# One layer of forgetting attention on eight cores: row maxima and sums joined by per-partition scalars, a remainder moved to GpSimd, the first input pieces on other queues

## The chip, the cores and the metric

The kernel runs on all 8 cores of one Trainium2 chip. Each core computes 128 of the 1,024 tokens of the output; no core talks to another. The metric is the device time in microseconds (us) of the slowest core; lower is better. The kernel before took 295.35 us, the median of three runs (294.42 to 295.95).

## The reference

The model has one layer here (DEPTH is 1), so only the forgetting-attention branch runs. In short:

```python
h = rmsnorm(x, ln_pre)                              # x: 1024 tokens x 1024
q, k, v, z, fl = split(h @ w_in)                    # 16 heads of 64; fl: 16 columns
cum = cumsum(log_sigmoid(fl + b_f))
logits = q @ k.T / 8 + cum[t] - cum[s]              # causal
o = softmax(logits) @ v
y = (o * silu(z)) @ w_out
x1 = x + rmsnorm(y, ln_post)
out = x1 + (p @ ple_w_proj) * sigmoid(x1 @ ple_w_gate + ple_b_gate)
```

p is the per-layer embedding input (1,024 tokens x 256).

## The kernel before

**Precision.** Every float32 operand of a matmul is split into two parts: a rounded "high" part (written by ScalarE, a copy into the type float32r) and a "remainder", the value minus its high part (a subtraction, on VectorE or GpSimd). Each product is then three matmuls: high by high, remainder by high, high by remainder. So every input, weight and intermediate passes two conversions before TensorE can use it. The weights come in "units" of 128 x 1024, loaded by SyncE (`load_unit`, L449), split by ScalarE (`split_hi`, L778) and then by VectorE (L936) or GpSimd (L537).

**The stages.** First V (and the forget columns) for all tokens, in three chunks of heads (`v_chunk`, L593): each chunk runs over 8 blocks of 128 input features (k) and 8 tiles of 128 tokens, one PSUM bank per tile. Between chunks the banks are drained by ScalarE (even tiles, L822 and L823) and VectorE (odd tiles); ScalarE squares the rows of x for the norm (L804) ahead of those drains. Then Q and the gate Z of the core's own tokens; then the eight pairs of heads; then the output projection Y, the embedding product E, the second norm, the gate G, and the end. The order of the work after V is one list, `ORDER`, written out by hand; every engine goes through the whole list and does what is its own.

**A pair of heads.** A pair has 128 query rows per head. The keys are in two halves. For the early half each head has its logits in one step (j = 0 and 1); for the late half only 64 rows of each head have valid keys, so both heads share one step (`LATE`, j = 2): rows 0 to 63 are head 0, rows 64 to 127 head 1. Per pair: TensorE makes the logits (L692, L699); GpSimd adds the causal mask to the bias rows (L561); VectorE adds the bias and takes the minimum of the negated logits (L1059), into `nmax` and `late_top`; then the step `top` joins the two halves' extremes: a copy of the second head's late value to rows 0 to 63 (L1066), one tensor-with-tensor minimum of 64 x 2 elements (L1068), and two copies back to the late layout (L1071). Only then can ScalarE take the exponentials (L891), which add up their rows as they go. TensorE turns the probabilities (L716, L719), ScalarE and VectorE split them (L900, L904; L1085, L1087), TensorE weighs V with them (L738), VectorE folds the result (L1093), TensorE sums it (L745), VectorE gates it (L1103), TensorE turns the pair (L749). The step `sums` joins the row sums as `top` joins the maxima: a copy (L1076), one 64 x 2 tensor-with-tensor addition (L1078), a reciprocal (L1080). In between TensorE is given "fill" work, the K projection of the next pair (L661) or the first products of Y, so that it need not wait; K is drained by VectorE, ScalarE and VectorE (L1049, L866, L1051).

**The embedding input.** p arrives late, is copied to its high part by ScalarE (L862), and its remainder is made by VectorE (L1040, 128 x 256), right behind the gate of a head in the last pair. TensorE needs it for E, after Y.

**The start.** ScalarE's queue loads the norm weights `g_pre` (4 KB, L784), and then the first two pieces of the first input block, 256 tokens each (L786). SyncE's queue loads the first weight columns (L469), the third piece of that input block, 512 tokens (L470), the rest of the first weights (L471), and then everything else (L474, L449, L467). ScalarE scales and rounds each piece (L792), VectorE makes the remainder (L953), and TensorE starts on the first tiles. Until then TensorE multiplies ones by ones (L605): 13 such products after the constants are set, 5 more once the first weight columns have landed. In the profile each of these products is two matmul passes.

```python
WARM_UP = (13, 5)
FIRST_PARTS = (slice(0, 2 * P), slice(2 * P, 4 * P), slice(4 * P, T))
for n, first in zip(WARM_UP, ((const_set, 1), (w0_in, 16))):   # TensorE
    pe.wait_ge(*first)
    for _ in range(n):
        mm(ps[:, TT - 1, 0:P], ones[:], ones[:], start=True, stop=True)
```

Of the kernel before, what the change touches and what calls it, by code (L numbers as in the profile page):

```python
# [49 lines left out]
WARM_UP = (13, 5)  # L50
# [56 lines left out]
LATE = 2  # L107
# [21 lines left out]
def order():  # L129
# [4 lines left out]
    out, at = [], 0  # L134
# [74 lines left out]
    out += [("p_hi",)]  # L209
    split(("G", 0, 0))  # L210
    out += [("reduce", pr, j) for j in range(STEPS)] + [("top", pr)] + [("exp", pr, j) for j in TURN_SEQ]
    out += [("o_sum", h0 - 1), ("gate", h0 - 1), ("p_lo",)]
# [32 lines left out]
def build(nc, x_t, x_n, xq, xq_t, p_t, mask, w_units, f_bias, g_pre, g_post, b_gate, scratch, rstd_row, out):  # L245
    with ExitStack() as ctx:
# [159 lines left out]
        def _(sp):  # L406
# [63 lines left out]
            sp.dma_start(v[:, 0, FIRST_PARTS[2]], x_t[0, :, FIRST_PARTS[2]]).then_inc(x0_in[2], 16)  # L470
# [60 lines left out]
        def _(pool):  # L531
# [21 lines left out]
            for what, *a in ORDER:  # L553
                if what in ("split", "lo"):
                    split_lo(a[0])
                elif what == "mask":
# [4 lines left out]
                    tt(cb_part[j], cb_part[j], mask_sb[:, half(j // LATE)], ALU.add).then_inc(cb_masked, 1)  # L561
                elif what == "v_split":
                    h = a[0]
                    pool.wait_ge(vs_hi, h + 1)
                    tt(vs[:, h % 2, :, 1, :], v[:, :, h * HD:(h + 1) * HD], f32(vs[:, h % 2, :, 0, :]),  # L565
                       ALU.subtract).then_inc(vs_lo, 1)

        @block.tensor
        def _(pe):
# [31 lines left out]

            for n, first in zip(WARM_UP, ((const_set, 1), (w0_in, 16))):
                pe.wait_ge(*first)
                for _ in range(n):
                    mm(ps[:, TT - 1, 0:P], ones[:], ones[:], start=True, stop=True)  # L605
# [165 lines left out]
        def _(act):  # L771
# [11 lines left out]

            act.dma_start(g_pre_sb[:], g_pre).then_inc(g_pre_in, 16)  # L784
            for part, landed in zip(FIRST_PARTS[:2], x0_in):
                act.dma_start(v[:, 0, part], x_t[0, :, part]).then_inc(landed, 16)  # L786
# [56 lines left out]
            for what, *a in ORDER:  # L843
# [41 lines left out]
                elif what == "exp":  # L885
                    pr, j = a
                    act.wait_ge(top_set, 4 * pr + (4 if j == LATE else 2))
# [42 lines left out]
        def _(dve):  # L930
# [93 lines left out]
            for what, *a in ORDER:  # L1024
# [13 lines left out]
                elif what == "p_lo":  # L1038
                    dve.wait_ge(p_hi, 1)
                    tt(p_sp[1], p_raw, f32(p_sp[0]), ALU.subtract).then_inc(p_lo, 1)  # L1040
# [21 lines left out]
                elif what == "top":  # L1062
                    pr = a[0]
                    pair = slice(2 * pr, 2 * pr + 2)
                    dve.wait_ge(logits_set, STEPS * (pr + 1))
                    nc.vector.tensor_copy(late_top[side[0], pr, 1:2], late_top[side[1], pr, 0:1]).then_inc(top_set, 1)  # L1066
                    dve.wait_ge(top_set, 4 * pr + 1)
                    tt(nmax[side[0], pair], nmax[side[0], pair], late_top[side[0], pr], ALU.min).then_inc(top_set, 1)  # L1068
                    dve.wait_ge(top_set, 4 * pr + 2)
                    for r in range(2):  # L1070
                        nc.vector.tensor_copy(late_max[side[r], pr:pr + 1], nmax[side[0], 2 * pr + r:2 * pr + r + 1]).then_inc(top_set, 1)  # L1071
                elif what == "sums":
# [4 lines left out]
                    dve.wait_ge(sum_set, 2 * pr + 1)  # L1077
                    tt(rsum[side[0], pair], rsum[side[0], pair], late_sum[side[0], pr], ALU.add).then_inc(sum_set, 1)  # L1078
                    dve.wait_ge(sum_set, 2 * pr + 2)
# [146 lines left out]
```

## Time and profile before

| what | value |
|---|---|
| time, median of 3 runs (lowest, highest) | 295.35 us (294.42, 295.95) |
| the profiled execution's own time | 294.46 us |
| its span, core 0, the slowest | 292.6 us |
| spans of the 8 cores | 290.4 to 292.6 us |
| TensorE busy | 283.4 us of 292.6 |
| VectorE, ScalarE, GpSimd busy | 164.5, 150.5, 128.4 us |

The span runs from the first to the last instruction of a core; the time of an execution is a little longer than the span of its slowest core. In the rows below, PE is TensorE, PEld its weight loads, DVE VectorE, ACT ScalarE, POOL GpSimd, SP SyncE; a name with a q (SPq) is an engine's issuing of DMAs. L and a number is a line of the kernel. `out<-in` names what is written and read, and x2 that two such instructions are shown as one. In brackets stands how long the engine had been idle before, and what ended that.

### The profile page before, as it was taken

How to read it: one execution, taken by the hardware profiler on the slowest of the kernel's cores; microseconds unless marked ns; L12 is line 12 of the kernel's file. 1: busy time of each engine (PE TensorE's matmuls, PEld its weight loads, DVE VectorE, ACT ScalarE, POOL GpSimd, SP SyncE). 2: the span in 40 equal slices, each digit the busy share in tenths (PEclk: the TensorE clock that was granted, in tenths of full speed). 3: DMA queues.
4: the chain of work that ended last, by engine and by line, in shares of the span. 5: the costliest groups of instructions: out<-in, count | busy, mean ns of one | idle time of the engine just before them, and what ended most of it. 6: DMA issues, size and time to landing. Idle time of an engine off the chain costs nothing.

```text
span 292.6 us, 4251 instructions; the slowest of 8 cores (290.4 to 292.6 us)
## 1 busy us (share of the span) xinstructions
PE 283.4 (97%) x1588; PEld 247.5 (85%) x1588; DVE 164.5 (56%) x298; ACT 150.5 (51%) x263; POOL 128.4 (44%) x81
## 2 busy tenths in 40 slices
PE   7899999999999999999999999999999998998994
PEld 7899989999999988888787878788787876877684
DVE  1648220285730266664576675765666566684774
ACT  2745450965511386835544728363544545785481
POOL 2000000048300333764186693937386499697200
PEclk9999999999999999999999999999999999999999
DMA  7999379206648238833407052132614428859401
GB/s 121 315 313 319 120 232 309 98 0 184 211 133 255 74 136 261 267 91 138 113 2 243 9 163 92 72 111 74 177 40 107 106 80 259 279 125 337 164 0 72
DMA packets 19094, 45.37 MB, mean 155 GB/s; under 512 B 2161, under 2 KB 6129, under 8 KB 19074
## 3 DMA queue, kind: packets, MB, share of 16 engines
q1 hardware_dynamic: 18642, 44.84, 49.1%
q10 hardware_dynamic: 432, 0.27, 0.7%
q8 instruction: 12, 0.20, 0.3%
q14 instruction: 8, 0.07, 0.1%
HBM read 44.51 MB, written 0.59 MB: 154 GB/s over the span
## 4 chain that ended last, share of the span: by engine, by line
PE 77%; DMA 7%; DVE 6%; ACT 4%; SPq 2%; POOL 2%; issue 1%; DVEq 0%
PE ps L661 42%; PE ps L593 21%; PE ps L738 4%; DMA v<-x_t 4%; DMA wraw<-w_units 3%; PE ps L692 2%; PE ps L719 2%; PE ps L699 2%; SPq L474 2%; POOL lc L561 1%; ACT lc L891 1%; ACT lc L804 1%; DVE xl_split L953 1%; PE ps L716 1%; DVE lc L1059 1%
## 5 line engine op out<-in xcount | busy, mean ns | idle before, releaser
L661 PE MATMUL ps<-xh,wsp_split 128*128 128x512 f32 x224 | 79.1, 408 | 0.0
L661 PEld LDWEIGHTS ps<-xh,wsp_split 128*128 128x128 f32 x224 | 42.2, 188 | 8.5
L593 PE MATMUL ps<-wsp_split,xh 128*128 128x336 f32 (+2 forms) x192 | 45.3, 320 | 0.8 <-DVE xl_split L953 0.8
L661 PE MATMUL ps<-xl_split,wsp_split 128*128 128x512 f32 x112 | 43.9, 392 | 0.0
L537 POOL TENSOR_TENSOR pt<-wraw,pt 128x768 fp32r<-128x768 f32 (+1 forms) x2 | 6.0, 3001 | 68.6 <-ACT pt L778 68.6
L561 POOL TENSOR_TENSOR lc<-lc,mask_sb 128x512 f32<-128x512 f32 x24 | 34.5, 1464 | 0.2 <-DMA lc<-scratch 0.2
L593 PEld LDWEIGHTS ps<-wsp_split,xh 128*128 128x128 f32 x192 | 33.2, 188 | 1.3 <-DVE xl_split L953 0.8
L537 POOL TENSOR_TENSOR wsp_split<-wsp,wsp_split 128x1024 fp32r<-128x1024 f32 x7 | 16.7, 2386 | 32.5 <-ACT wsp_split L778 32.5
L593 PE MATMUL ps<-wsp_split,xl_split 128*128 128x336 f32 (+2 forms) x96 | 30.7, 320 | 0.0
L1051 DVE TENSOR_TENSOR kt__split<-kw,kt__split 128x512 fp32r<-128x512 f32 x16 | 17.2, 1075 | 13.7 <-ACT kt__split L866 13.7
L891 ACT ACTIVATE lc<-lc,nmax 128x512 f32<-128x512 f32 x16 | 11.5, 716 | 24.7 <-DVE nmax L1068 24.7
L565 POOL TENSOR_TENSOR vs<-v,vs 128x512 fp32r<-128x512 f32 x16 | 20.7, 1297 | 7.2 <-ACT vs L875 7.2
L661 PEld LDWEIGHTS ps<-xl_split,wsp_split 128*128 128x128 f32 x112 | 21.2, 189 | 3.1
L1059 DVE CUSTOM_DVE_ANT_0 lc<-ps,lc 128x512 f32<-128x512 f32 x24 | 15.4, 689 | 9.1 <-PE ps L692 9.1
L593 PEld LDWEIGHTS ps<-wsp_split,xl_split 128*128 128x128 f32 x96 | 18.0, 188 | 0.0
L866 ACT ACTIVATE kt__split<-kw 128x512 fp32r<-128x512 f32 x16 | 10.1, 629 | 13.5 <-DVE kw L1049 13.4
L953 DVE SCALAR_TENSOR_TENSOR xl_split<-v,g_pre_sb,xh 128x512 fp32r<-128x512 f32 (+2 forms) x13 | 11.0, 871 | 9.9 <-ACT xh L798 4.9
L593 PE MATMUL ps<-vs,xh 128*128 128x320 f32 (+1 forms) x64 | 15.3, 324 | 0.6 <-ACT v L823 0.6
L1049 DVE TENSOR_TENSOR kw<-ps,rstd_b 128x512 f32<-128x512 f32 x16 | 11.0, 687 | 8.5 <-PE ps L661 8.5
L593 PE MATMUL ps<-pt,xh 128*128 128x336 f32 (+1 forms) x64 | 15.8, 329 | 0.0
L904 ACT ACTIVATE pt<-ps 128x416 fp32r<-128x416 f32 x16 | 8.2, 513 | 13.1 <-PE ps L719 13.1
L593 PE MATMUL ps<-kt__split,xh 128*128 128x336 f32 (+1 forms) x64 | 14.4, 312 | 0.0
(203 smaller groups left out, 633.0 us busy)
## 6 DMA issues: line engine op xcount, KB each, us to landing
wraw<-w_units SPq DMA_DIRECT2D x14, 512.0 KB, 5.5
lc<-x_n SPq DMA_DIRECT2D x8, 512.0 KB, 10.2
lc<-scratch SPq DMA_DIRECT2D x16, 256.0 KB, 4.4
wsp<-w_units SPq DMA_DIRECT2D x8, 512.0 KB, 3.8
xl<-w_units SPq DMA_DIRECT2D x7, 512.0 KB, 7.2
lc<-w_units SPq DMA_DIRECT2D x6, 512.0 KB, 5.4
v<-x_t SPq DMA_DIRECT2D x4, 512.0 KB, 12.6
lc<-scratch SPq DMA_DIRECT2D x16, 128.0 KB, 4.0
```

Source lines behind the costliest of these rows:

```text
L537: tt(w_split(u, 1), w_raw(u), f32(w_split(u, 0)), ALU.subtract).then_inc(w_lo_pool, 1)
L561: tt(cb_part[j], cb_part[j], mask_sb[:, half(j // LATE)], ALU.add).then_inc(cb_masked, 1)
L565: tt(vs[:, h % 2, :, 1, :], v[:, :, h * HD:(h + 1) * HD], f32(vs[:, h % 2, :, 0, :]), ALU.subtract).then_inc(vs_lo, 1)
L593: m = mm(ps[:, t, 0:w], (xh, xl)[S_HALF[e]][:, k, t * P:(t + 1) * P], w_split(u, M_HALF[e])[:, k % 2 * w:(k % 2 + 1) * w], start=(k == 0 a ...
L661: i = mm(to, lhs, rhs, start=(first and e == 0 and (kind != "G" or h == 1)), stop=(last and e == MMS - 1))
L738: m = mm(ps[:, OB[h], 0:2 * P].rearrange("p (h q) -> p h q", h=2)[:, :, 0:valid(key)], vs[:, h % 2, key].rearrange("p h d -> p (h d)"), pr ...
L866: A(kt_[:, pr % 2, 0, half(n)], kw[:], ACT.Copy).then_inc(k_hi, 1)
L891: A(lp_part[j], lp_part[j], ACT.Exp, scale=-1.0, bias=top, accum_out=total).then_inc(probs_set, 1)
L953: stt(out=xl[:, k, tokens], in0=v[:, k, tokens], scalar=g_pre_sb[:, k:k + 1], in1=f32(xh[:, k, tokens]), op0=ALU.mult, op1=ALU.subtract).t ...
L1049: tt(kw[:], ps[:, (A_BANK, B_BANK)[n]], rstd_b[:, half(n)], ALU.mult).then_inc(k_whole, 1)
L1051: tt(kt_[:, pr % 2, 1, half(n)], kw[:], f32(kt_[:, pr % 2, 0, half(n)]), ALU.subtract).then_inc(k_lo, 1)
L1059: nc.vector.tensor_tensor_reduce(out=lp_part[j], in0=ps[:, SB + j], in1=cb_part[j], scale=-SCALE, scalar=BIG, op0=ALU.add, op1=ALU.min, ac ...
```

## The change

Four edits. The two joins, `top` and `sums`, no longer use one tensor-with-tensor instruction of 64 x 2 elements; they use two tensor-with-scalar instructions of 64 x 1, the second operand being a per-partition scalar read from memory (the counts of the semaphores follow). The remainder of the embedding input is made by GpSimd instead of VectorE, two steps earlier in the order: between the remainders of two weight units. The first input piece becomes ScalarE's first load, ahead of `g_pre`; the second piece goes to SyncE's queue, ahead of the third. And the warm-up is 8 products, then 2 after the first weight columns have landed, then 3 after the first input piece has landed.

```diff
-WARM_UP = (13, 5)
+WARM_UP = (8, 2, 3)
...
-    out += [("p_hi",)]
+    out += [("p_hi",), ("p_lo",)]
     split(("G", 0, 0))
...
-    out += [("o_sum", h0 - 1), ("gate", h0 - 1), ("p_lo",)]
+    out += [("o_sum", h0 - 1), ("gate", h0 - 1)]
...
             sp.dma_start(w_raw(0)[:, FIRST_COLS], w_units[0, :, FIRST_COLS]).then_inc(w0_in, 16)
-            sp.dma_start(v[:, 0, FIRST_PARTS[2]], x_t[0, :, FIRST_PARTS[2]]).then_inc(x0_in[2], 16)
+            for part, landed in zip(FIRST_PARTS[1:], x0_in[1:]):
+                sp.dma_start(v[:, 0, part], x_t[0, :, part]).then_inc(landed, 16)
...
+                elif what == "p_lo":
+                    pool.wait_ge(p_hi, 1)
+                    tt(p_sp[1], p_raw, f32(p_sp[0]), ALU.subtract).then_inc(p_lo, 1)
...
-            for n, first in zip(WARM_UP, ((const_set, 1), (w0_in, 16))):
+            for n, first in zip(WARM_UP, ((const_set, 1), (w0_in, 16), (x0_in[0], 16))):
...
+            act.dma_start(v[:, 0, FIRST_PARTS[0]], x_t[0, :, FIRST_PARTS[0]]).then_inc(x0_in[0], 16)
             act.dma_start(g_pre_sb[:], g_pre).then_inc(g_pre_in, 16)
-            for part, landed in zip(FIRST_PARTS[:2], x0_in):
-                act.dma_start(v[:, 0, part], x_t[0, :, part]).then_inc(landed, 16)
...
-                elif what == "p_lo":
-                    dve.wait_ge(p_hi, 1)
-                    tt(p_sp[1], p_raw, f32(p_sp[0]), ALU.subtract).then_inc(p_lo, 1)
...
                     nc.vector.tensor_copy(late_top[side[0], pr, 1:2], late_top[side[1], pr, 0:1]).then_inc(top_set, 1)
-                    dve.wait_ge(top_set, 4 * pr + 1)
-                    tt(nmax[side[0], pair], nmax[side[0], pair], late_top[side[0], pr], ALU.min).then_inc(top_set, 1)
-                    dve.wait_ge(top_set, 4 * pr + 2)
+                    dve.wait_ge(top_set, 5 * pr + 1)
+                    for r in range(2):
+                        head_top = nmax[side[0], 2 * pr + r:2 * pr + r + 1]
+                        ts(head_top, head_top, late_top[side[0], pr, r:r + 1], None, ALU.min).then_inc(top_set, 1)
+                    dve.wait_ge(top_set, 5 * pr + 3)
...
-                    dve.wait_ge(sum_set, 2 * pr + 1)
-                    tt(rsum[side[0], pair], rsum[side[0], pair], late_sum[side[0], pr], ALU.add).then_inc(sum_set, 1)
-                    dve.wait_ge(sum_set, 2 * pr + 2)
+                    dve.wait_ge(sum_set, 3 * pr + 1)
+                    for r in range(2):
+                        head_sum = rsum[side[0], 2 * pr + r:2 * pr + r + 1]
+                        ts(head_sum, head_sum, late_sum[side[0], pr, r:r + 1], None, ALU.add).then_inc(sum_set, 1)
+                    dve.wait_ge(sum_set, 3 * pr + 3)
                     nc.vector.reciprocal(rinv[:, pair], rsum[:, pair]).then_inc(rinv_set, 1)
```

## Rows read from the trace of the kernel before

**Rows 1.** The page, busy time of each engine (us, share of span, instructions).

```profile
PE 283.4 (97%) x1588; PEld 247.5 (85%) x1588; DVE 164.5 (56%) x298; ACT 150.5 (51%) x263; POOL 128.4 (44%) x81
```

**Rows 2.** Waits of TensorE on core 0: us in total, times, longest us.

```profile
PE ps L749 <- DVE oz L1103: 0.8, 1, 0.8
PE ps L593 <- DVE xl_split L953: 0.8, 2, 0.5
PE ps L745 <- DVE o_fold L1093: 0.8, 1, 0.8
PE ps L593 <- ACT v L823: 0.6, 1, 0.6
```

**Rows 3.** Source lines L1068, L1078 and L1051, core 0: ns min/median/max, first and last start.

```profile
L1068 DVE TENSOR_TENSOR nmax<-nmax,late_top x8: 153/218/1816, 142.3 to 258.7; 64x2 f32<-64x2 f32 x8
...
L1078 DVE TENSOR_TENSOR rsum<-rsum,late_sum x8: 152/1866/2385, 149.5 to 265.0; 64x2 f32<-64x2 f32 x8
...
L1051 DVE TENSOR_TENSOR kt__split<-kw,kt__split x16: 691/867/2479, 128.3 to 253.4; 128x512 fp32r<-128x512 f32 x16
```

**Rows 4.** Timeline, core 0, 239 to 249 us (start us, us, engine, line).

```profile
239.95 2.40 POOL L537 TENSOR_TENSOR v_split<-v,v_split 128x1024 fp32r<-128x1024 f32 x1
...
240.36 0.15 DVE L1066 COPY late_top<-late_top 64x1 f32<-64x1 f32 x1
...
240.54 1.82 DVE L1068 TENSOR_TENSOR nmax<-nmax,late_top 64x2 f32<-64x2 f32 x1
...
242.31 2.39 POOL L537 TENSOR_TENSOR wsp_split<-wsp,wsp_split 128x1024 fp32r<-128x1024 f32 x1
...
242.75 0.28 DVE L1103 SCALAR_TENSOR_TENSOR oz<-ps,rinv,sz 128x64 f32<-128x64 f32 x1
...
243.09 0.33 PE L749 MATMUL ps<-ident,oz 128*128 128x128 f32 x1 [0.83 <-DVE oz L1103]
...
245.18 1.56 DVE L1051 TENSOR_TENSOR kt__split<-kw,kt__split 128x512 fp32r<-128x512 f32 x1 [1.54 <-ACT kt__split L866]
...
248.08 0.69 PE L738 MATMUL ps<-pt,vs 128*128 128x256 f32 x4 [0.40 <-DVE lc_split L1085]
```

**Rows 5.** Timeline, core 0, the last pair, 259 to 267 us.

```profile
259.73 2.02 DVE L1040 TENSOR_TENSOR xl_split<-xl,xh 128x256 fp32r<-128x256 f32 x1
...
263.98 2.37 POOL L537 TENSOR_TENSOR rstd_b_split<-rstd_b,wraw_split 128x1024 fp32r<-128x1024 f32 x1
...
264.98 1.39 DVE L1078 TENSOR_TENSOR rsum<-rsum,late_sum 64x2 f32<-64x2 f32 x1
```

**Rows 6.** Timeline, core 0, after the last Y product, 270 to 273 us.

```profile
270.30 2.40 POOL L537 TENSOR_TENSOR xl_split<-xl,xh 128x1024 fp32r<-128x1024 f32 x1 [1.61 <-ACT xh L778]
...
272.13 0.21 DVE L1116 TENSOR_SCALAR ycol<-ycol 128x1 f32<-128x1 f32 x1
```

**Rows 7.** Timeline, core 0, the start, 0 to 9 us.

```profile
1.18 0.42 SPq L470 DMA_DIRECT2D v<-x_t  x1
...
1.47 6.53 PE L605 MATMUL ps<-ones 128*128 128x128 f32 x36 [1.47 <-POOL ones L542]
...
3.23 0.34 DVE L961 CAST wsp_split<-wraw 128x336 fp32r<-128x336 f32 x1 [3.23 <-DMA wraw<-w_units]
...
7.09 0.51 ACT L792 ACTIVATE xh<-v,g_pre_sb 128x256 fp32r<-128x256 f32 x1 [3.45 <-DMA v<-x_t]
...
8.34 0.55 PE L593 MATMUL ps<-wsp_split,xh 128*128 128x336 f32 x2 [0.34 <-DVE xl_split L953]
```

**Rows 8.** Timeline, core 0, ScalarE and TensorE at the second V chunk's start.

```profile
33.23 1.53 ACT L778 ACTIVATE wsp_split<-wraw 128x640 fp32r<-128x640 f32 x2 [6.38 <-DMA wraw<-w_units]
...
39.45 0.53 PE L593 MATMUL ps<-vs,xh 128*128 128x320 f32 x2 [0.57 <-ACT v L823]
```

**Rows 9.** Windows, core 1: stretch, length, PE busy (x), granted clock, DMA share, GB/s.

```profile
276.00:278.00 2.00, 2.00 (x7) 0.50 0.00 0
```

**Rows 10.** Source line L605, core 0, the warm-up passes: ns min/median/max.

```profile
L605 PE MATMUL ps<-ones x36: 274/421/582, 1.5 to 7.7; 128*128 128x128 f32 x36
```

More of the change, by code:

```diff
@@ L886, in _ @@
                     pr, j = a
-                    act.wait_ge(top_set, 4 * pr + (4 if j == LATE else 2))
+                    act.wait_ge(top_set, 5 * pr + (5 if j == LATE else 3))
                     h = 2 * pr + j
@@ L1063, in _ @@
                     pr = a[0]
-                    pair = slice(2 * pr, 2 * pr + 2)
                     dve.wait_ge(logits_set, STEPS * (pr + 1))
                     nc.vector.tensor_copy(late_top[side[0], pr, 1:2], late_top[side[1], pr, 0:1]).then_inc(top_set, 1)
-                    dve.wait_ge(top_set, 4 * pr + 1)
-                    tt(nmax[side[0], pair], nmax[side[0], pair], late_top[side[0], pr], ALU.min).then_inc(top_set, 1)
-                    dve.wait_ge(top_set, 4 * pr + 2)
+                    dve.wait_ge(top_set, 5 * pr + 1)
[3 more added lines that the diff above has]
+                    dve.wait_ge(top_set, 5 * pr + 3)
                     for r in range(2):
```

## The prediction

> **What bounds the kernel now.** I read the busy shares first: TensorE works 283.4 us of a span of 292.6 [rows 1]. Beside the warm-up, which counts as work here, a change to the other engines can pay no more than the 9.2 us that TensorE does not work, and only where TensorE waits for them. So the second view is TensorE's list of waits on core 0, the slowest [rows 2]; the reader is to see that it is short. Two entries of 0.8 us stand in the last two pairs of heads, and a smaller one before L738, told below, goes with the first of these; 0.8 us lie at the start, and 0.6 us at the start of the second V chunk. Nothing is listed for the pairs before: whatever the joins cost there is hidden already.
>
> The third view is the small joins themselves. The same instruction of 64 x 2 elements takes 0.15 us at its shortest and 1.8 or 2.4 at its longest [rows 3]; that is no work, it is a wait inside the instruction. The timeline says for what. The join of the maxima that starts at 240.54 ends at 242.36, just as GpSimd's subtraction of 239.95 ends (242.35) and before the next one has taken hold [rows 4]. The join of the sums that starts at 264.98 ends at 266.37, and GpSimd's piece of 263.98 ends at 266.35 [rows 5]. The copy at 240.36 ran in 0.15 us beside the same GpSimd work [rows 4]. So a VectorE instruction with two inputs in SBUF stands still until GpSimd is done; a small one with one input does not. TensorE's 0.83 us before L749 follow from the first case (the gate of a head, 242.75, stands behind the join in VectorE's queue), and the 0.8 us before L745 from the second (the fold stands behind it).
>
> **The joins.** Removed: 16 tensor-with-tensor instructions. Added: 32 tensor-with-scalar ones of 64 x 1. The trace has no such instruction on exactly these shapes. The nearest is L1116, a TENSOR_SCALAR on 128 x 1 with a per-partition scalar: 0.21 us at 272.13, while GpSimd works from 270.30 to 272.70 [rows 6]. The other near row is the copy, 0.15 us [rows 4]. So I price two at 0.30 to 0.42 us together, and take 0.4, since L1116 is the same kind of instruction. Upper bound: they are held like the old ones, no gain.
>
> Pair 6 of 0 to 7, maxima: 1.82 us become 0.4, so all behind it on VectorE comes 1.4 us earlier. The gate would be done at 242.75 + 0.28 - 1.4 = 241.6; TensorE is ready for L749 at 243.09 - 0.83 = 242.26 [rows 4]. The wait goes whole: **-0.83 us**. What is late next is the weighing at 248.08, which waits 0.40 for the last split of the probabilities [rows 4]. That comes through the exponentials (1.4 earlier), and on VectorE behind L1051, which subtracts two SBUF inputs and took 1.56 us from 245.18, so is held itself. It can now start some 1.4 us earlier, at 243.8, but GpSimd's piece of 242.31 runs until 244.70. An L1051 that nothing holds takes 0.69 us [rows 3], so it would end near 245.4, against 246.74 before: 1.3 us earlier, while TensorE comes 0.83 + 0.40 earlier. So most of the 0.40 goes too: **-0.35** (ends: 0 and -0.40).
>
> Last pair, sums: 1.39 us become 0.4, so the fold behind it comes 1.0 earlier, and TensorE's wait for it is 0.8 [rows 2]: **-0.79** (ends: 0 and -0.8). The next thing behind is the products of Y, whose inputs come from the gate of the same heads and so move along.
>
> In the other pairs the maxima's join took 0.22 us as a rule [rows 3], so ScalarE's exponentials start 0.2 us later there. I cost that at nothing: TensorE has fill work and no wait there [rows 2]. Should that cover be gone, it would be 6 x 0.2 = 1.2 us.
>
> Here a page speaks against the change. By row, the one-element TENSOR_SCALAR is not held [rows 6]. The Trainium skill, page SBUF — State Buffer, section "Who interferes with whom", says that a two-SBUF-input instruction contends with a GpSimd one that reads SBUF (the trace agrees: 1.82 and 1.39 us), but also that copy and tensor_scalar can enter a two-port mode and then contend. By that half of the rule the gain in both pairs would be nothing; by the row it is the sum above. I go by the row.
>
> **The embedding remainder.** VectorE loses 2.02 us at 259.73, most of it held again [rows 5]. TensorE shows no wait in that stretch [rows 2], so this pays nothing. GpSimd gains a 128 x 256 subtraction: a quarter of its 2.39 us for 1,024 columns [rows 4] is 0.6, the ends are 0.6 and 2.4. Queued behind it are one weight remainder, the piece of 263.98 [rows 5], one more, and the piece of 270.30, ahead of which GpSimd was idle 1.61 us [rows 6]. That idle time takes up the 0.6; without it the gate's products would come late by what is left of it, at most 0.8. GpSimd now waits for `p_hi`, with those remainders queued behind; ScalarE makes p's copy ahead of the copy that the next remainder needs anyway. Zero (ends 0 and +0.8).
>
> **The start.** The first piece lands at 7.09 now, issued second on its queue. The first weight columns, issued first on theirs, land at 3.23 [rows 7]. As a first load, the piece should land between those two, nearer to 3.23 as it is the same kind of place; `g_pre`, now second, is small and decides with it. From landing to the first real matmul is 8.34 - 7.09 = 1.25 us. The warm-up now has 26 passes in place of 36: at 6.53/36 = 0.18 us each they end at 6.2 at the earliest. So the first matmul comes at 6.2 to 8.34, a gain of 0 to 2.1 us there. The second piece moves to SyncE, where each issue takes 0.42 us [rows 7] and all later loads on that queue are issued 0.42 us later; ScalarE's queue has one issue fewer. I cost that delay at nothing while the data, not the issuing, is late (the first piece lands at 7.09 [rows 7]); if that cover is gone, +0.42.
>
> But at 39.45 TensorE waits 0.57 us for ScalarE's drain of the first chunk, and ScalarE comes to that drain late because a weight piece landed only at 33.23, after 6.38 us of waiting [rows 8]. On this core, an earlier start only makes that wait longer. The slowest core is apt to be one of this kind, as a late weight piece is what makes it slow. So I keep **-0.2** of the 2.1 (ends +0.4 and -2.1).
>
> **Sum.** -0.83 - 0.35 - 0.79 - 0.2 = -2.17 us. The profiled execution took 294.46 (span 292.6 and 1.9 around it), so it would take 292.3. It lies 0.89 below the median; carried to 295.35 the sum gives **293.2 us**, 0.7% faster. About 0.5%, 1.5 us, is what a measurement of this kernel can tell from no change.
>
> **The rivals.**
> - *The next wait takes over* (chance 0.12). L1051 and its like still have two SBUF inputs. If it loses its turn to GpSimd's mask additions behind 244.70, the -0.35 goes and as much of the -0.83. What is left is -1.2: 294.15, within 0.5%. For it: L1051 is held now. Against: the gate at 242.75 does not stand behind it.
> - *The scalar form is held as well* (0.05). The two new instructions would stand in the same GpSimd piece as the old one, and the joins would end where they end now; only the start's 0.2 us is left, 295.15. Against it: L1116 [rows 6]. This is what the SBUF page's second half would do.
> - *The early start is kept* (0.14). If the late weight piece of [rows 8] is this execution's chance and the slowest core is elsewhere start-bound, another 1.1 us or so, half of 2.1, is kept: 292.0 us. For it: the first chunk's wait for the input is on TensorE's list; against it: the 0.57 us.
> - *The clock falls at the end* (0.09). Core 1 ran at a granted clock of 0.50, the 1.2 GHz level, from 276 to 278, after steady work [rows 9], and cost itself some 1.0 us in this stretch alone; core 0 did not. If the slowest core does so more often than before, 294.2: no change by this bound.
> - *The start goes cold* (0.04), the slower side. The place is TensorE's new wait for the first piece. The ten products before it end at about 1.47 + 20 x 0.18 = 5.1; if the piece lands at 7.09 as now, TensorE idles 2 us there, where before it was busy throughout. Warm-up passes took 421 ns in the median and 274 at the shortest [rows 10], so part of them seem to have run at the lower level. If TensorE then has to rise from it once more, and that takes as long as the whole warm-up, 6.53 us, half of that is lost, 3.3 us: 295.35 - 1.97 + 3.3 = 296.7, right at +0.5%. It decides from 4 us of matmuls at the low level on, when the loss passes the 2 us won later. Against it: the real matmuls follow at once, and the early landing would leave no gap.
> - The rest, 0.56, is the forecast, 292.6 to 293.8.
>
> **How the numbers follow.** The forecast and the kept start make "faster": 0.56 + 0.14 = 0.70. The next wait, the held scalar, the clock and a quarter of the cold start make "same": 0.12 + 0.05 + 0.09 + 0.01 = 0.27. The rest of the cold start is "slower": 0.03. The range goes from 291.9, the kept start, to 294.5, which takes in the next wait and the clock; outside are the held scalar, the cold start, and a part of the kept start and of the runs' own spread (294.42 to 295.95).
>
> **What would show it.** L1068's successor takes 0.2 us at most in every pair, its longest too; TensorE's waits at L749 and L745 are gone and the one at L738 is under 0.1. L1051 in pair 6 starts near 243.8 less any shift and still takes over 1 us. GpSimd's new piece takes 0.6 us. The first real matmul comes between 6.2 and 7.5 us, and on the slowest core the wait at the second chunk grows by what the start won. Wrong would be: joins of over 1 us, a new wait on TensorE between 250 and 290 us, or real matmuls at 1.2 GHz after the start.

## The result, and the profile after

The changed kernel takes 0.995 of the time of the kernel before, with a 95% interval of 0.9929 to 0.997: 0.5% faster. The interval ends below 1, but 0.5% is also the least that the prediction took a measurement of this kernel to tell from no change. Carried to the 295.35 us of before that is 293.9 us; 293.2 was forecast, with a range of 291.9 to 294.5. Executions that ran disturbed are left out of this and of every ratio below.

The first view is the list of the cores' spans with their mean granted TensorE clock, of the profiled execution of the changed kernel (293.93 us).

```profile
core: us from the first to the last instruction, mean granted TensorE clock
core 0: 288.9 us, clock 1.000
core 1: 287.0 us, clock 1.000
core 2: 291.7 us, clock 0.994
core 3: 291.5 us, clock 0.994
core 4: 287.1 us, clock 1.000
core 5: 290.0 us, clock 0.994
core 6: 291.5 us, clock 0.988
core 7: 289.2 us, clock 0.994
```

The reader is to see two groups. The three cores with a clock of 1.000 end at 287.0 to 288.9 us; before, the six cores at 0.999 or 1.000 ended at 290.4 to 292.6. The five others end at 289.2 to 291.7, and the slowest, which sets the time, is among them. So the change makes a core at full clock some 3 us quicker, and something takes a part of it back on those cores that count.

**What was won** stands in three views of core 0, the core of [rows 2 to 6]: TensorE's waits (us in total, times, longest), the source lines of the joins (ns min/median/max, first and last start), and the timeline.

```profile
PE ps L609 <- POOL ones L543: 1.5, 1, 1.5
PE ps L609 <- DMA wraw<-w_units: 0.6, 1, 0.6
PE ps L597 <- DVE wsp_split L939: 0.6, 1, 0.6
PE ps L597 <- DVE xl_split L956: 0.6, 1, 0.6
PE ps L771 <- DVE v L1136: 0.4, 1, 0.4
```

```profile
L1069 DVE TENSOR_SCALAR nmax<-nmax,late_top x16: 194/200/205, 141.0 to 256.0; 64x1 f32<-64x1 f32 x16
...
L1081 DVE TENSOR_SCALAR rsum<-rsum,late_sum x16: 195/200/207, 148.2 to 262.2; 64x1 f32<-64x1 f32 x16
```

```profile
239.20 0.32 DVE L1069 TENSOR_SCALAR nmax<-nmax,late_top 64x1 f32<-64x1 f32 x2
...
242.35 1.56 DVE L1051 TENSOR_TENSOR kt__split<-kw,kt__split 128x512 fp32r<-128x512 f32 x1 [0.70 <-ACT kt__split L869]
...
262.05 0.33 DVE L1081 TENSOR_SCALAR rsum<-rsum,late_sum 64x1 f32<-64x1 f32 x2
...
259.69 0.75 POOL L565 TENSOR_TENSOR xl_split<-xl,xh 128x256 fp32r<-128x256 f32 x1
...
265.06 4.78 POOL L538 TENSOR_TENSOR xl_split<-xl,xh 128x1024 fp32r<-128x1024 f32 x2
```

All 32 instructions of the joins take 194 to 207 ns, in every pair, and 13 of them lie wholly within a running GpSimd piece; before, the longest took 1.8 and 2.4 us [rows 3]. The waits of 0.8 us for the gate and the fold are off the list, and with them the 0.40 before the weighing [rows 2, 4]. L1051, which still has two SBUF inputs, is still held (1.56 us at 242.35, as long as in [rows 4]), and nobody waits for it.

**What is new** is the last line of the waits: TensorE waits for L1136 before the first turn of x1. On the eight cores this is 0.4, 0, 0.2, 0.3, 0, 0.7, 0.6 and 0 us. The timeline of core 6 shows how it comes about:

```profile
269.62 0.16 DVE L1121 RECIPROCAL ycol<-ycol 128x1 f32<-128x1 f32 x1 [0.27 <-ACT ycol L917]
269.81 1.11 DVE L1123 SCALAR_TENSOR_TENSOR ycol<-ycol 128x1 f32<-128x1 f32 x1
...
266.16 4.74 POOL L538 TENSOR_TENSOR xl_split<-xl,xh 128x1024 fp32r<-128x1024 f32 x2
...
271.69 0.83 PE L771 MATMUL ps<-ident,v 128*128 128x128 f32 x4 [0.59 <-DVE v L1136]
272.45 1.12 PE L765 MATMUL ps<-lc,ones 1*128 1x512 f32 x2
273.51 0.44 PE L771 MATMUL ps<-ident,v 128*128 128x128 f32 x2
273.88 0.69 PE L765 MATMUL ps<-kw,ones 1*128 1x256 f32 x2
274.50 0.79 PE L665 MATMUL ps<-xh,xqt_split 128*128 128x512 f32 x1
```

L1123 has one column and takes 219 to 221 ns on every core before the change (where it is L1120); here it takes 1.11 us and ends at 270.92, just when GpSimd's last pieces end (266.16 + 4.74 = 270.90). It is the next two-SBUF-input instruction that stands still beside GpSimd. It takes 219 ns on two cores and 220 on a third, which reach it after GpSimd's last piece has ended, and 685 to 1162 on the five others, which reach it within that piece.

**What took the gain back** is in the windows of core 6: stretch, length, busy time of PE, PEld, DVE, ACT and POOL, granted clock, DMA share, GB/s.

```profile
8.00:10.00 2.00, 1.89 (x7) 1.92 (x8) 1.96 (x4) 1.97 (x4) 0.00 (x0) 0.57 1.21 308
10.00:12.00 2.00, 2.00 (x9) 2.00 (x9) 0.92 (x3) 0.72 (x1) 0.00 (x0) 0.58 0.84 307
...
274.00:278.00 4.00, 4.00 (x11) 2.96 (x12) 1.76 (x3) 0.48 (x2) 0.00 (x0) 0.57 0.00 0
```

Twice the granted clock goes to 0.50, the 1.2 GHz level, for some 3.4 us (the windows average it with full speed); by their means each fall costs (1 - 0.57) x 4 = 1.7 us. The later fall is the one of [rows 9]: it follows on a stretch in which TensorE has only the turns of x1 (L771, 128 columns) and the one-row bias products (L765), 271.69 to 274.50 in the timeline of core 6. It stands in this stretch on two of eight cores before the change and on five after it. The earlier one, at the start, is on core 6 alone, and on no core before.

The start itself is uneven. The first real matmul comes at 6.33 to 9.49 us, 7.63 in the mean of the cores (7.64 to 9.11, 8.43, before). The timeline of core 3 shows the worst:

```profile
1.47 3.53 PE L609 MATMUL ps<-ones 128*128 128x128 f32 x16 [1.47 <-POOL ones L543]
6.41 1.38 PE L609 MATMUL ps<-ones 128*128 128x128 f32 x10 [1.41 <-DMA wraw<-w_units]
9.49 0.55 PE L597 MATMUL ps<-wsp_split,xh 128*128 128x336 f32 x2 [1.70 <-DVE xl_split L956]
...
8.24 1.52 ACT L795 ACTIVATE xh<-v,g_pre_sb 128x256 fp32r<-128x256 f32 x3 [5.08 <-DMA g_pre_sb<-g_pre]
```

ScalarE waits 5.08 us for `g_pre`, the small load that is now second on its queue; it lands at 4.15 to 8.24 us on the eight cores, and the first weight columns at 3.46 to 6.39 (3.20 to 3.51 before). TensorE stands still between the parts of the warm-up.

### The profile page after: what moved, and what is told of

The parts are those of the page before. It is cut to its first block, busy times and chain, and to the rows that moved or that the text cites. A ratio compares the mean times of both kernels' runs of the same rounds, so it can differ in the third digit from the quotient of the medians.

```text
span 291.5 us, 4247 instructions; the slowest of 8 cores (287.0 to 291.7 us)
## 1 busy us (share of the span) xinstructions
PE 282.3 (97%) x1578; PEld 246.7 (85%) x1578; DVE 154.5 (53%) x313; ACT 149.7 (51%) x263; POOL 127.8 (44%) x82
## 4 chain that ended last, share of the span: by engine, by line
PE 94%; DMA 2%; DVE 1%; ACT 1%; issue 0%; ACTq 0%; DVEq 0%
PE ps L665 47%; PE ps L597 31%; PE ps L742 5%; PE ps L703 2%; PE ps L696 2%; DMA g_pre_sb<-g_pre 2%; PE ps L723 2%; PE ps L720 1%; PE ps L749 1%; PE ps L765 1%; PE ps L771 1%; PE ps L682 0%; PE ps L753 0%; PE ps L617 0%; DVE ycol L1123 0%
## 5 line engine op out<-in xcount | busy, mean ns | idle before, releaser
L1051 DVE TENSOR_TENSOR kt__split<-kw,kt__split 128x512 fp32r<-128x512 f32 x16 | 15.6, 972 | 13.8 <-ACT kt__split L869 13.8
L1096 DVE TENSOR_REDUCE o_fold<-ps 128x128 f32<-128x256 f32 x16 | 6.8, 425 | 16.0 <-PE ps L742 16.0
L878 ACT ACTIVATE vs<-v 128x512 fp32r<-128x512 f32 x16 | 10.0, 630 | 9.9 <-PE ps L742 9.7
```

The costliest lines, as they stand in the source:

```text
L878: A(vs[:, h % 2, :, 0, :], v[:, :, h * HD:(h + 1) * HD], ACT.Copy).then_inc(vs_hi, 1)
L1051: tt(kt_[:, pr % 2, 1, half(n)], kw[:], f32(kt_[:, pr % 2, 0, half(n)]), ALU.subtract).then_inc(k_lo, 1)
```

## The experiments

Twelve kernels were run. For each, this table gives the ratio to the kernel before with its 95% interval, and what the cores did in the executions that the ratio counts. A core is called fallen in an execution when its mean granted clock is below 0.997 (one fall as above makes 0.994), twice fallen when it is below 0.990. "Span without" and "with" are the mean spans of the cores without and with a fall. The changed kernel was timed on an occasion of its own, so its spans may stand some tenths of a us aside; the others share the runs of before within their group of four (in the second and the third group 62 of 184 and 29 of 88 cores of before are fallen, and the mean of all cores is 292.0 in each).

| kernel | ratio (95%) | fallen (twice) | span without, with | all cores |
|---|---|---|---|---|
| before (first group's runs) | 1 | 73 (4) of 184 | 291.5, 292.9 | 292.0 |
| the change | 0.995 (0.9929, 0.997) | 24 (11) of 72 | 288.2, 290.9 | 289.1 |
| e1_joins | 0.9896 (0.9849, 0.9942) | 17 (0) of 48 | 289.2, 290.8 | 289.7 |
| e2_plo | 1.0033 (1.0007, 1.006) | 24 (0) of 64 | 291.8, 293.5 | 292.4 |
| e3_start | 0.9998 (0.9977, 1.002) | 39 (2) of 88 | 291.1, 292.5 | 291.7 |
| e4_joins_start | 0.9952 (0.9926, 0.9978) | 30 (13) of 72 | 288.8, 291.5 | 289.9 |
| e5_norm | 0.9966 (0.9936, 0.9997) | 34 (10) of 80 | 289.2, 291.2 | 290.0 |
| e6_old_warm | 0.9925 (0.9891, 0.9959) | 32 (2) of 80 | 288.9, 290.7 | 289.6 |
| e7_no_start | 0.9927 (0.9901, 0.9954) | 15 (0) of 48 | 289.1, 290.8 | 289.6 |
| e8_bias | 0.991 (0.9882, 0.9938) | 16 (1) of 96 | 289.1, 290.1 | 289.3 |
| e9_warm_bias | 0.9888 (0.9832, 0.9945) | 2 (0) of 32 | 288.8, 289.9 | 288.9 |
| e10_joins_bias | 0.9887 (0.985, 0.9925) | 2 (0) of 40 | 289.2, 291.1 | 289.2 |
| e11_bias_only | 0.9993 (0.9968, 1.0017) | 4 (0) of 64 | 291.4, 293.2 | 291.5 |
| e12_joins_plo_bias | 0.9891 (0.9852, 0.9929) | 3 (0) of 48 | 289.1, 290.2 | 289.2 |

### The parts, one by one

**The joins alone.** The kernel before with this alone, in both steps:

```diff
-tt(nmax[side[0], pair], nmax[side[0], pair], late_top[side[0], pr], ALU.min)
+for r in range(2):
+    ts(head_top, head_top, late_top[side[0], pr, r:r + 1], None, ALU.min)
```

> The kernel before with the joins alone changed. My theory: the joins carry the whole gain. TensorE's waits before the pair's turn (0.83 us), before the last sum (0.79) and most of the 0.40 before L738 go on every core; the instructions of the joins take at most 0.22 us each. From the second V chunk's first matmul to the end of the span, a core whose clock does not fall needs about 2.4 us less than before (252.2 to 253.2 us there, now 249.8 to 250.8). Ratio to before 0.993 (0.990 to 0.996). Rival one, the start carries it: ratio over 0.997. Rival two, the end's clock falls eat it: five or more of the eight cores show a granted clock of 0.994 or less and the ratio is over 0.996.

Measured: 0.9896. A core without a fall ends 2.3 us earlier (289.2 against 291.5), and falls are about as frequent as before (17 of 48). The ratio lies just below the 0.990 to 0.996 that were expected. By the middle values the joins alone are worth about twice what the whole change is worth.

**The embedding remainder alone**, `p_lo` on GpSimd:

```diff
-    out += [("p_hi",)]
+    out += [("p_hi",), ("p_lo",)]
...
-    out += [("o_sum", h0 - 1), ("gate", h0 - 1), ("p_lo",)]
+    out += [("o_sum", h0 - 1), ("gate", h0 - 1)]
```

> The kernel before with the embedding input's remainder alone moved to GpSimd. My theory: nothing on the time (ratio 0.998 to 1.002), since TensorE never waited there; GpSimd's piece takes 0.74 us and its later pieces come 0.7 us later. In this kernel the sums' join and the gap before it hold the end back as before, so the norm's small subtraction (SCALAR_TENSOR_TENSOR on ycol) is reached later than GpSimd's last piece or within it; if it is held it takes 0.5 to 1.2 us instead of 0.22. Rival: GpSimd's delay makes the gate's products late and costs 0.5 us or more (ratio over 1.0015).

Measured: 1.0033, a small loss of the size that the rival has, and not the nothing of the theory. Its waits of TensorE on core 0, and its timeline:

```profile
PE ps L748 <- DVE o_fold L1093: 1.3, 1, 1.3
PE ps L752 <- DVE oz L1103: 0.8, 1, 0.8
```

```profile
262.83 0.72 POOL L564 TENSOR_TENSOR xl_split<-xl,xh 128x256 fp32r<-128x256 f32 x1
...
265.88 2.37 POOL L537 TENSOR_TENSOR rstd_b_split<-rstd_b,wraw_split 128x1024 fp32r<-128x1024 f32 x1
...
266.40 1.86 DVE L1078 TENSOR_TENSOR rsum<-rsum,late_sum 64x2 f32<-64x2 f32 x1
```

The piece of 0.72 us puts GpSimd's later pieces back, so the sums' join, still of the old form, meets its holder (265.88 to 268.25) earlier in its course and stands 1.86 us instead of 1.39 [rows 5]; TensorE's wait for the fold grows from 0.8 to 1.3. It is so on all eight cores: the join takes 1.86 to 1.89 us (1.36 to 1.40 before), and the wait is 1.3. An edit that costs nothing in one place costs in another where the same GpSimd queue holds someone.

**The start alone**, the loads and the warm-up of the change:

> The kernel before with the start alone changed (input pieces, g_pre and warm-up). My theory: the first real matmul comes 0.8 us earlier in the mean over the cores (8.4 to 7.6), not 2.1, because the gain weights, now second on ScalarE's queue, land last, and the first weight columns land at 4 to 6 us instead of 3.2 to 3.5. The second V chunk then starts at most 0.5 us earlier in the mean, and the slowest core gains 0 to 0.4 us: ratio 0.998 to 1.000. Rival: the early start is kept whole on the slowest core, ratio 0.996 or less. Rival on the other side: the late first weight columns cost it, ratio over 1.001.

Measured: 0.9998. The mean core wins 0.3 us (291.7 against 292.0), and the time, that of the slowest of eight, wins nothing that can be told. In its profiled execution TensorE waits 0.4 to 1.0 us for ScalarE's drain at the second V chunk (L823) on five of the eight cores; before, on one, for 0.6 [rows 2]. Two cores fall at 8 to 14 us, where none does before.

**Joins and start**, the change with `p_lo` back on VectorE:

> The changed kernel with the embedding input's remainder back on VectorE. My theory: the move to GpSimd is what costs the changed kernel part of its gain. It puts GpSimd's last weight remainder 0.7 us later, so that the norm's subtraction on ycol (two inputs in SBUF, L1123 there) is held: 0.69 to 1.16 us on five cores, 0.22 on three. With the move undone it takes 0.22 us on every core, TensorE's wait of 0.2 to 0.7 us before L771 is gone, fewer cores (three or less) show a clock fall at the end, and the ratio to before is 0.992 to 0.993 where the change has 0.995. Rival: the changed kernel's smaller gain is the clock alone, which falls by chance; then as many cores fall here and the ratio is 0.995 again.

Measured: 0.9952, as the full change, and not as the joins alone (0.9896; the two intervals overlap from 0.9926 to 0.9942). So the theory that `p_lo` on GpSimd costs the difference falls: it is not what takes the joins' gain back; the start is, though by itself it costs nothing that can be told. 13 of 72 cores fall twice, against none of 48 with the joins alone. The new wait is also here without `p_lo`: L1123 takes 1.44 us on core 0, and that core then shows the longest fall of all, in the windows (PE alone):

```profile
270.00:272.00 2.00, 1.07 (x6) 1.00 0.02 6
272.00:274.00 2.00, 2.00 (x7) 0.80 0.00 0
274.00:276.00 2.00, 2.00 (x5) 0.50 0.00 0
276.00:278.00 2.00, 2.00 (x6) 0.50 0.00 0
278.00:280.00 2.00, 2.00 (x8) 0.50 0.00 0
```

### What takes the gain back

**The norm's small products as tensor-with-scalar**, in the changed kernel:

```diff
-stt(out=work_, in0=inv, scalar=mean, in1=inv, op0=ALU.mult, op1=ALU.mult)
+ts(work_, inv, mean, inv, ALU.mult, ALU.mult)
-stt(out=factor, in0=work_, scalar=-3.0, in1=inv, op0=ALU.add, op1=ALU.mult)
+ts(factor, work_, -3.0, inv, ALU.add, ALU.mult)
```

> The changed kernel with the norm's two small products on one column (L1123, L1125) written as tensor_scalar with per-partition scalars, the form of the joins. Theory: the new TensorE wait before the x1 turns (0.2 to 0.7 us on six cores, none on two) is L1123 held beside GpSimd's last weight remainder, in the form with two SBUF tensors. Then L1123 takes 0.15 to 0.25 us on all eight cores (219 to 1162 ns in the changed kernel), no core waits more than 0.1 us for L1136, and a core whose clock doesn't fall ends 0.3 us earlier (median 288.2 us in the changed kernel, 287.9 here). Time 0.992 to 0.995 of the kernel before. Rival: the wait comes from ScalarE's square root and its table ahead of L1121; then it stays at 0.2 to 0.7 us.

Measured: the mechanism as expected, the time not. L1123 takes 272 to 274 ns on all eight cores, on four of them wholly within GpSimd's last piece, and no core is listed with a wait for L1136; from the start of the last two sum products (L749) to the first turn (L771) it is 7.07 to 7.22 us on every core, where the changed kernel has 7.09 to 7.90. But the time is 0.9966, above the 0.992 to 0.995 expected, and a core without a fall ends at 289.2, not 287.9. A wait of 0.3 us in the mean is smaller than what the start scatters, and the falls stay (34 of 80). So the wait is explained, and it is not shown to be any of the loss. Why a core without a fall ends some 1 us later than in the change (288.2, on its own occasion) is not known.

**The old warm-up in the changed kernel**, with the new loads kept:

```diff
-WARM_UP = (8, 2, 3)
+WARM_UP = (13, 5)
```

> The changed kernel with the warm-up of before (13 and 5 dummy products instead of 8, 2 and 3); the new loads stay. Theory: the clock falls at 8 to 14 us come from TensorE standing idle between the shorter warm-up's parts. Then no core shows a granted clock of 0.50 before 20 us, cores with two falls in one execution go from 11 of 72 to at most 3 of 72, and the time is 0.991 to 0.993 of the kernel before (0.995 with the short warm-up). Rival: the falls come from the loads, since the first weight columns now land at 3.46 to 6.39 us instead of 3.20 to 3.51 and TensorE waits for them in either warm-up; then a fall before 20 us stays on one or two of eight cores and the time is 0.994 to 0.996.

Measured: 0.9925, as the theory has it; twice fallen 2 of 80 instead of 11 of 72, and no core falls at 8 to 14 us in the profiled execution. By these counts the shortened warm-up does the harm and the reordered loads do none; the ratio alone does not part this kernel from the change, as the intervals overlap. Over all the profiled executions a fall begins before 20 us on 5 of 40 cores with the short warm-up and on 2 of 72 with the old one (e2 and e12, at 11 to 16 us).

**No new start**, the joins, `p_lo` on GpSimd and the norm of e5:

> The kernel before with the joins by per-partition scalars, the embedding remainder on GpSimd, and the norm's two small products as tensor_scalar; the start is that of before. Theory: the new start gives a core 0.5 us and takes more than that back through clock falls. Then a core without a fall ends at 288.3 to 288.8 us (289.1 with the joins alone), two falls in one execution stay under 3 in 100 cores, and the time is 0.988 to 0.991 of the kernel before, lower than that of the full change with the same norm by 0.3 to 0.5%. Rival: the start costs nothing and the difference between the joins alone (0.9896) and the full change (0.995) was the scatter of the runs; then both with the new norm come out within 0.2% of each other.

Measured: 0.9927 against 0.9966 with the new start (e5), 0.39% apart, in the direction and of the size of the theory. The ratio lies above the 0.988 to 0.991 that were expected, and the cores without a fall end 0.3 us later than the latest expected (289.1); the two intervals overlap, as those of e1 and e4 do (0.9896 against 0.9952); that two pairs agree is what shows it.

**The bias products moved**, in the changed kernel:

```diff
-    out += [("post_norm",), ...] + [("fill", "E", 0, n, k) for k in range(PK) for n in range(2)]
+    out += [("post_norm",), ...] + [("fill", "E", 0, n, 0) for n in range(2)]
+    out += [("gate_bias", 0)] + [("fill", "E", 0, n, k) for k in range(1, PK) for n in range(2)]
...
-    out += [("gate_bias", 0), ("x1_turn", 2), ..., ("x1_split", 1), ("gate_bias", 2)]
+    out += [("gate_bias", 2), ("x1_turn", 2), ..., ("x1_split", 1)]
```

> The changed kernel with the first one-row bias product moved from behind the second x1 turn to between the embedding's products, and the second one from behind the third x1 turn to ahead of it. Nothing else is changed. Theory: the clock falls at 272 to 280 us (five of eight cores in the changed kernel's profiled run) come from the 2.5 us in which TensorE has only transposes and one-row products; with that stretch cut to 1.5 us at most one core in eight falls there, the slowest core ends 1.5 us earlier, and the time is 0.988 to 0.991 of the kernel before. The x1 turns' wait for L1136 goes to 0 on most cores too, since they start 0.8 us later. Rival: the falls follow from something else; then three to five of eight cores fall in that stretch and the time is 0.994 to 0.996.

Measured: 0.991, with no fall between 260 and 286 us on any of the eight cores of the profiled execution. Its timeline, core 4:

```profile
269.12 1.12 PE L766 MATMUL ps<-lc,ones 1*128 1x512 f32 x2
270.17 0.73 PE L666 MATMUL ps<-xqt_split,xh 128*128 128x512 f32 x2
...
271.67 0.60 PE L772 MATMUL ps<-ident,v 128*128 128x128 f32 x4
272.19 0.69 PE L766 MATMUL ps<-kw,ones 1*128 1x256 f32 x2
272.82 0.44 PE L772 MATMUL ps<-ident,v 128*128 128x128 f32 x2
273.13 0.47 PE L666 MATMUL ps<-xh,xqt_split 128*128 128x512 f32 x1
```

The same work, in another order: the 1.12 us of one-row products stand among full ones, the stretch of small ones lasts 1.5 us (271.67 to 273.13) instead of 2.8 (271.69 to 274.50 on core 6 of the change), and TensorE no longer waits for L1136, though L1124 (L1123 in the change) still takes 751 to 1201 ns on five cores: the turns come after it. The one fall that is left in this execution is at the start, on core 2 at 8 to 12 us.

### The causes together

**Old warm-up and moved bias products**, in the changed kernel:

> The changed kernel with the warm-up of before and with the bias products moved into the embedding's products. If the clock falls have two separate causes, the shorter warm-up at the start and the stretch of transposes and one-row products at the end, then both kinds are gone here: at most one core in ten shows a fall, the slowest core ends within 1.5 us of the mean of the cores, and the time is 0.985 to 0.989 of the kernel before (0.9925 with the old warm-up alone, 0.991 with the bias alone). If the two effects are the same one, it is no lower than 0.990.

Measured: 0.9888, 2 of 32 cores fallen. Each edit takes away its own falls: in the profiled execution none begins before 20 us or between 270 and 280, and the one that is left, on core 2, is at 39.8 to 43.2 us, in neither place. So there are two kinds of fall with a cause each. That their costs in time add up is not shown: from e8 (0.991), which keeps the short warm-up, this cannot be told apart. The slowest core still ends 1.7 us above the mean of the cores (290.6 against 288.9), not within 1.5.

**Joins and moved bias products alone:**

> The kernel before with the joins by per-partition scalars and the bias products moved; the start and the embedding remainder are those of before. If the joins are the whole gain of the change, this has at most one fall in ten cores, a core without one ends at 289.0 us as with the joins alone, and the time is 0.985 to 0.989. If the new start or the moved remainder is worth something once the falls are gone, this is slower than the kernel with the old warm-up and the moved bias by 0.2% or more.

Measured: 0.9887. It needs neither the new start nor GpSimd, and equals e9; a core without a fall ends at 289.2, as expected. It is, with e9 and e12, the fastest by its middle value, 0.6% under the change, and its interval ends just below that of the change. Against the joins alone (0.9896) nothing can be told.

**The moved bias products alone**, in the kernel before:

> The kernel before with nothing but the bias products moved. It has falls in 65 of 184 cores; if the stretch at the end causes nearly all of them, at most one core in ten falls here, a core without one ends at 291.4 us as before, and the time is 0.993 to 0.997. The TensorE waits of 0.8 us for the joins stay. If the falls are tied to the joins' waits instead, they stay at a third of the cores, and the time is 0.998 to 1.001.

Measured (the expectation's 65 of 184 are 73 and 62 by the table's bound, in the first and the second group): 0.9993, a miss: the falls go (4 of 64 instead of a third), but the time does not, beyond what can be told. The mean core wins 0.5 us (291.5 against 292.0). The slowest of eight hardly does (293.1 against 293.4): before, cores without a fall already differ by over 2 us (290.4 to 292.6 in the profiled execution). In four of the eight executions the slowest core is now a late one without a fall, in the other four it is the one core that still falls.

**Joins, `p_lo` on GpSimd, moved bias products:**

> The kernel with the joins and the moved bias, and the embedding remainder on GpSimd. Alone, the remainder on GpSimd cost 0.3%, because GpSimd's later piece held the sums join in its two-tensor form for 0.5 us longer; with the joins in the other form nothing is held by it. Then this is within 0.2% of the kernel with the joins and the bias, a core without a fall within 0.3 us of it (289.0), and no TensorE wait between 250 and 275 us is over 0.3 us. Rival: GpSimd's piece costs by itself; then cores without a fall end 0.3 us or more later, and L1123 takes 0.4 us or more on some cores.

Measured: 0.9891 against 0.9887, cores without a fall 289.1 against 289.2: the piece on GpSimd costs no time here. The rival's second sign is there all the same: L1124 takes 662, 752 and 1165 ns on three cores, and at most 263 on any core of e10, without the piece. It is held, and nobody waits.

## Why the prediction came out as it did

**The joins** were sized right and a little low. All 32 take 0.2 us, 0.33 for two where 0.4 was put; the waits at both places are gone on all cores, and the one before the weighing too. A core without a fall wins 2.3 us in e1, against the sum's -0.83 - 0.35 - 0.79 = -1.97. Where the other 0.3 us come from, no run tells apart. The rival of the next wait fell: L1051 starts earlier, is held 1.56 us, and delays nobody.

**The scalar form held as well** is refuted here: each of the 32 instructions took 194 to 207 ns, the last of them (262.05) with GpSimd's pieces running back to back from 259.69 on. The Trainium skill, page SBUF — State Buffer, section "Who interferes with whom", says that tensor_scalar can contend, but only "when their operands meet the conditions" of a two-port mode; the prediction read it without that condition. In this trace the form of one column did not contend, 13 times out of 13 within a GpSimd piece. The other half of that rule, two SBUF inputs, the trace bears out once more: L1123, 219 ns before, took 1.11 us on core 6.

**The embedding remainder**: the piece takes 0.75 us, as 0.6 was put. The step that failed is its cover, GpSimd's 1.61 us of idle time ahead of the last piece [rows 6], which the prediction left whole for the piece. The joins take most of it first: with them alone (e1) it is 0.44 to 0.49 us on five cores and gone on three, while with the piece alone (e2) it is 1.60 us or more on every core. The timeline of e1, core 2:

```profile
267.08 2.40 POOL L537 TENSOR_TENSOR xl_split<-xl,xh 128x1024 fp32r<-128x1024 f32 x1 [0.47 <-ACT xh L778]
```

In the changed kernel it is gone on all eight, and the last two pieces run back to back, until 269.84 on core 0. The one that meets them is not the gate's products but the norm's L1123, which the prediction did not name: 0 to 0.7 us of wait, 0.27 in the mean, inside the end of +0.8. On its own the edit costs 0.3% (e2), with the joins and the bias products moved nothing (e12 against e10).

**The start** was put at -0.2 and is the term that was wrong in sign. Alone it is nothing (0.9998); with the joins it takes back about half of them, 0.6% in e1 against e4 and 0.4% in e7 against e5. What the prediction gave as the reason to keep only 0.2 holds: an earlier start makes the wait at the second V chunk longer (e3). The step that failed is the landing "nearer to 3.23" with a warm-up of 26 passes to match: `g_pre` landed at up to 8.24 and the first weights at up to 6.39, the warm-up ran dry, and five of eight cores had their first matmul later than the 7.5 that was given as the latest. The rival of the cold start, given 0.04, has happened on single cores, at 1.7 us and not at 3.3, and not on all. The late landing by itself does no harm that can be told, as long as the warm-up lasts over it (e6, e9).

**The clock falling at the end**, a rival with 0.09 and a price of about 1 us on the slowest core, came true beside the forecast and not instead of it. In all nine executions of the change that count, the slowest core is a fallen one; before, in 16 of 23. Moving the two products takes the change from 0.995 to 0.991, the old warm-up alone takes it to 0.9925, and both to 0.9888. With the old warm-up and the old loads, moving the products gains nothing that can be told (e10 against e1, e11 against before), so the loss is seen only where both kinds of fall are. Two of the three signs of being wrong that the prediction names have come, a new wait between 250 and 290 us and real matmuls at the 1.2 GHz level after the start. So the mechanism of the joins was right, but that the number was near is in part luck: a gain somewhat larger than forecast met a loss that the forecast had only in its rivals.

**Left open**: why cores fall twice so often only where the short warm-up and the joins come together (34 of 224 in the change, e4 and e5; 2 of 88 with the start alone; 2 of 176 with the joins and the old warm-up). Part of them are a fall at the start plus one at the end, part one at 40 to 45 us plus one at the end (e4, core 5; e6, core 7), part a long one at the end, and the recorded means of the clock don't tell them apart. Nor does any run part the shorter length of the warm-up from the waits inside it.

## What to carry to other kernels

A tiny VectorE instruction whose time varies tenfold is a wait, here for GpSimd; write it with one SBUF tensor and per-partition scalars, then look down the same queue for the next two-input one that the shift pushes beside GpSimd. With eight cores, read the clock and span of each core: the time is that of the slowest, so a gain on every core can be eaten by a fall on one, and a gain of the mean alone may not show in the time (e11). Put TensorE's small work, such as one-row products and short transposes, between full matmuls, and don't shorten a warm-up for a landing that is not sure on every core.

## What the runs showed that was not expected

A warm-up that stops can lose more than the granted clock says. In e5, core 0, TensorE stood still 0.98 us between the warm-up's parts; then, in the timeline and the windows:

```profile
6.22 2.50 PE L609 MATMUL ps<-ones 128*128 128x128 f32 x10 [0.98 <-DMA wraw<-w_units]
8.38 0.91 PE L597 MATMUL ps<-wsp_split,xh 128*128 128x336 f32 x2
9.09 0.48 PE L597 MATMUL ps<-wsp_split,xl_split 128*128 128x336 f32 x1
...
10.35 0.32 PE L597 MATMUL ps<-wsp_split,xl_split 128*128 128x336 f32 x1
```

```profile
6.00:7.00 1.00, 0.78 (x3) 1.00 1.03 174
7.00:8.00 1.00, 1.00 (x7) 1.00 1.04 263
8.00:9.00 1.00, 1.00 (x6) 1.00 1.06 268
```

The ten passes take 2.50 us where core 6 of the change had them in 1.38, and the first two matmuls 0.91 us where they take 0.55 on most cores, though the granted clock stands at 1.00 throughout. The matmul at 9.09 takes 0.48 us, as the like one of core 6 of the change does (at 8.66) with the granted clock at 0.50, and the one at 10.35 takes 0.32. So here the lower level is to be read from the durations, not from that column. The second real matmul takes 0.42 to 0.48 us at a granted clock of 1.00 on seven of the 40 profiled cores with the short warm-up (in e3, e5 and e8), and at most 0.32 on the 72 with the old one. The stop alone does not decide it: after one of 0.60 us the ten passes took 2.50 us on core 1 of e5 and 1.38 on core 4, and why is not known. The falls at the end are the other way round: there the column shows them, and they followed the order of a few products. In the profiled executions of the five kernels with the bias products moved, none of 40 cores has a fall that begins between 270 and 280 us; in the nine others it is 22 of 72.
